# The order of VectorE's work between a router and its experts, and bf16 operands for one-hots

**Trace summary.** How to read it: one execution, slowest core, us unless ns; L and a number is a source line. 1 busy time by engine, 2 the same in 40 slices (tenths; PEclk the granted TensorE clock), 3 DMA queues, 4 the chain that set the end, 5 groups by cost and what they waited for, 6 DMA issues and landing times.

```text
span 2085.8 us, 39568 instructions; the slowest of 8 cores (2057.1 to 2085.8 us)
## 1 busy us (share of the span) xinstructions
PE 1770.8 (85%) x10530; PEld 937.0 (45%) x10530; DVE 1237.7 (59%) x2500; ACT 965.3 (46%) x1579; POOL 589.2 (28%) x821
## 2 busy tenths in 40 slices
PE   1799898898997856999889699999999929889996
PEld 0334454454443433545444255555555515444553
DVE  1563656647556534655455467666666547667775
ACT  1354556556554612433333364455554305445554
POOL 2110202112111212333333222221222114455664
PEclk9887899999999877999999899999999959999998
DMA  9745466374553782366683479779875463656410
GB/s 192 126 83 130 83 136 118 86 147 82 112 92 72 191 223 71 119 211 186 187 173 94 153 160 203 169 177 183 147 172 118 116 205 96 201 176 202 138 56 1
DMA packets 100093, 291.14 MB, mean 140 GB/s; under 512 B 30496, under 2 KB 43168, under 8 KB 97568
## 3 DMA queue, kind: packets, MB, share of 16 engines
q0 software_dynamic: 47952, 130.45, 32.9%
q1 hardware_dynamic: 51792, 157.00, 25.3%
HBM read 307.48 MB, written 141.69 MB: 215 GB/s over the span
## 4 chain that ended last, share of the span: by engine, by line
PE 66%; issue 13%; DVE 9%; SPq 4%; DMA 4%; ACT 3%; DVEq 1%; POOL 0%; POOLq 0%; ACTq 0%
PE psum L767 13%; PE psum L945 7%; PE psum L791 6%; PE psum L1047 6%; PE psum L499 6%; PE psum L1188 5%; PE psum L1171 5%; PE psum L1221 4%; PE psum L955 3%; PE psum L1021 3%; PE psum L493 3%; DMA wc<-ab_in 2%; SPq L683 2%; PE psum L1008 2%; PE psum L759 2%
## 5 line engine op out<-in xcount | busy, mean ns | idle before, releaser
L767 PE MATMUL psum<-wc,arena 128*128 x1760 | 414.1, 390 | 42.2 <-SPq L698 36.4
L767 PEld LDWEIGHTS psum<-wc,arena 128*128 128x128 bf16 x1760 | 172.6, 100 | 238.6 <-issue 68.1
L774 DVE SCALAR_TENSOR_TENSOR arena<-psum,arena 128x256 bf16<-128x256 f32 x220 | 106.1, 482 | 206.9 <-ACT arena L773 165.5
L945 PE MATMUL psum<-wc 128*128 128x512 bf16 x768 | 210.1, 406 | 0.5 <-ACT wc L948 0.5
L791 PE MATMUL psum<-wc,arena 128*128 x880 | 207.9, 379 | 1.9 <-ACT arena L782 1.9
L773 ACT ACTIVATE arena<-psum 128x256 f32<-128x256 f32 x220 | 84.3, 383 | 268.5 <-PE psum L767 223.5
L678 POOL DMA_INDIRECT arena<-scr,arena x110 | 127.5, 1159 | 280.1 <-DVE arena L796 212.3
L796 DVE TENSOR_TENSOR arena<-psum,arena 128x512 f32<-128x512 f32 x220 | 152.2, 692 | 55.9 <-PE psum L791 36.7
L1011 ACT ACTIVATE arena<-psum 128x1024 bf16<-128x1024 f32 (+1 forms) x180 | 130.4, 741 | 72.5 <-PE psum L1008 39.2
L760 ACT ACTIVATE arena<-psum 128x1024 bf16<-128x1024 bf16 x110 | 112.6, 1023 | 96.1 <-PE psum L759 89.0
L753 DVE SCALAR_TENSOR_TENSOR arena<-arena 128x1024 bf16<-128x1024 f32 x110 | 140.5, 1277 | 21.8 <-DMA arena<-scr,arena 21.8
(11 more groups left out here) (192 smaller groups left out, 3046.7 us busy)
## 6 DMA issues: line engine op xcount, KB each, us to landing
mwb<-moe_w POOLq DMA_DIRECT2D x96, 512.0 KB, 8.6
wc<-mwb SPq DMA_DIRECT2D x96, 512.0 KB, 11.1
scr<-arena SPq DMA_DIRECT2D x64, 512.0 KB, 8.6
wc<-x SPq DMA_DIRECT2D x32, 512.0 KB, 8.1
arena<-x SPq DMA_DIRECT2D x32, 512.0 KB, 5.1
wc<-scr SPq DMA_DIRECT2D x32, 512.0 KB, 7.1
arena<-scr SPq DMA_DIRECT2D x32, 512.0 KB, 9.1
wc<-ab_in POOLq DMA_DIRECT2D x8, 512.0 KB, 24.9
```

The source lines that it names most:

```text
L767: r = e.matmul(bank(q), lhsT=xT[i][:, kc, :], rhs=wsl(t, q, kc), start=(kc == 0), stop=(kc == 7))
L945: A("pe", lambda e, kc=kc: e.matmul(bank(b), lhsT=wab[q][:, kc, j * 128:(j + 1) * 128], rhs=yT[:, kc, :], start=(kc == 0), stop=(kc == 7)) ...
```

**Old kernel.**

- time, median of 3: 2072.21 us (2068.0 to 2073.86)
- the profiled execution: 2087.48 us, span of its slowest core 2085.8 us
- busy in the span: PE 85%, VectorE 59%, ScalarE 46%, GpSimd 28%
- layer 0: last router matmul to first expert matmul: 761.74 to 806.61 us
- layer 1: first expert matmul: 1715.35 us

**Reference program.**

```python
def reference(x, ...):                       # x: (8, 4096, 1024) float32
    h = x
    for layer in range(2):
        y = rmsnorm(h, norm_mix_g[layer])
        y = pool_attn_mixer(y, ...) if layer == 0 else sgu_mixer(y, ...)
        h = h + y
        h = h + hier_moe(rmsnorm(h, norm_ffn_g[layer]), ...)
    return rmsnorm(h, final_norm_g)

def hier_moe(h, ...):                        # 4 groups of 4 experts, d_expert 256
    t = h.reshape(-1, D_MODEL)
    g_logits = t @ wg_router + bg_router
    g_top, g_idx = lax.top_k(g_logits, 1)
    g_w = softmax(g_logits)[g_idx]
    e_top, e_idx = lax.top_k(router of the chosen group, 2)
    combine = two weights g_w * softmax(e_top) per token
    act = silu(t @ w_gate) * (t @ w_up) * combine
    return act @ w_down
```

**Patch.** The last stretch's router work gets priority 780, and its token weights 795, both ahead of `build_tiles` (list 800, tables 805). A bf16 copy of the row 0..127 (`iotab`) and bf16 ranks and tile numbers (`wv`, `tvb`) become the operands of the one-hot operations. Two of the closing operations of the list read PSUM directly.

```diff
-                    P.pr = base + 20
+                    P.pr = base + 20 if st < NS - 1 else 780.0
                     r3(st, p)
...
-                dv(lambda e: e.tensor_tensor(out=lw[:, st * 4:(st + 1) * 4, :], in0=cfv("iota").unsqueeze(1).broadcast_to([128, 4, 128]), in1=wv[:, :].unsqueeze(2).broadcast_to([128, 4, 128]), op=ALU.is_equal),
+                dv(lambda e: e.tensor_tensor(out=lw[:, st * 4:(st + 1) * 4, :], in0=iotab[:, :].unsqueeze(1).broadcast_to([128, 4, 128]), in1=wv[:, :].unsqueeze(2).broadcast_to([128, 4, 128]), op=ALU.is_equal),
...
                 if st == NS - 1:
-                    P.pr += 20
+                    P.pr = 795.0
...
-            px = ar(pf + "px", [128, 3, T]); ge = ...
+            px = ar(pf + "px", [128, 2, T]); tvb = ar(pf + "tvb", [128, 32], BF16); ge = ...
...
-            dv(lambda e: e.tensor_tensor(out=tv[:, :], in0=tv[:, :], in1=tv0[:, :], op=ALU.add), ["tv"] + [("tv0", l, s) for s in range(NS)], ["tv"], 32)
+            dv(lambda e: e.tensor_tensor(out=tvb[:, :], in0=tv[:, :], in1=tv0[:, :], op=ALU.add), ["tv"] + [("tv0", l, s) for s in range(NS)], ["tvb"], 32)
...
-                iT = cfv("iota")[:, 0:T]
-                dv(lambda e, k=k, q=q: e.tensor_tensor(out=ro[k][:, :, :], in0=iT.unsqueeze(1).broadcast_to([128, 8, T]), in1=tv[:, 8 * q:8 * q + 8].unsqueeze(2).broadcast_to([128, 8, T]), op=ALU.is_equal),
+                iT = iotab[:, 0:T]
+                dv(lambda e, k=k, q=q: e.tensor_tensor(out=ro[k][:, :, :], in0=iT.unsqueeze(1).broadcast_to([128, 8, T]), in1=tvb[:, 8 * q:8 * q + 8].unsqueeze(2).broadcast_to([128, 8, T]), op=ALU.is_equal),
...
-                dv(lambda e, k=k, q=q: e.tensor_tensor(out=rw[k][:, :, 1, :], in0=ro[k][:, :, :], in1=cfv("iota")[:, 8 * q:8 * q + 8].unsqueeze(2).broadcast_to([128, 8, T]), op=ALU.mult),
+                dv(lambda e, k=k, q=q: e.tensor_tensor(out=rw[k][:, :, 1, :], in0=ro[k][:, :, :], in1=iotab[:, 8 * q:8 * q + 8].unsqueeze(2).broadcast_to([128, 8, T]), op=ALU.mult),
...
-            dv(lambda e: e.tensor_copy(px[:, 0:2, :], bank(b2)[:, 0:2 * T].rearrange("p (a b) -> p a b", a=2)), [("ps", b2)], ["px"], 110)
+            dv(lambda e: e.tensor_copy(px[:, 0, :], bank(b2)[:, 0:T]), [("ps", b2)], ["px"], 55)
+            dv(lambda e: e.scalar_tensor_tensor(out=px[:, 1, :], in0=bank(b2)[:, T:2 * T], scalar=128.0, in1=px[:, 0, :], op0=ALU.mult, op1=ALU.add), [("ps", b2), "px"], [(pf + "px", 1)], 55)
...
+        A("dve", lambda e: e.tensor_copy(iotab[:, :], cfv("iota")), reads=["cf"], writes=["iotab"], n=128)
```

More of the change, by code:

```diff
@@ L405, in build_program @@
         run24 = cst("run24", [128, NB]); rk = cst("rk", [128, 32]); oh24 = cst("oh24", [128, 32, NB], BF16)
-        idx = cst("idx", [128, 2, T], I32); tab = [cst("tab%d" % l, [1, 4 * T + 4], I32) for l in range(2)]
+        idx = cst("idx", [128, 2, T], I32); tab = [cst("tab%d" % l, [1, 4 * T + 4], I32) for l in range(2)]; iotab = cst("iotab", [128, 128], BF16)
         REST = cst.segs[0][0]
@@ L454, in mk_router @@
         def mk_router(pf, l, ar, rw, dst, hT, tl, lw, tv0):
-            ri = ar(pf + "ri", [128, 2, 4], I32); wv = ar(pf + "wv", [128, 4])
+            ri = ar(pf + "ri", [128, 2, 4], I32); wv = ar(pf + "wv", [128, 4], BF16)
             NR = len(rw)
@@ L553, in r3 @@
                 dv(lambda e: e.scalar_tensor_tensor(out=wv[:, :], in0=tv0[:, st * 4:(st + 1) * 4], scalar=-128.0, in1=rks, op0=ALU.mult, op1=ALU.add), [("tv0", l, st), ("rk", st)], [n("wv")], 4)
-                dv(lambda e: e.tensor_tensor(out=lw[:, st * 4:(st + 1) * 4, :], in0=cfv("iota").unsqueeze(1).broadcast_to([128, 4, 128]), in1=wv[:, :].unsqueeze(2).broadcast_to([128, 4, 128]), op=ALU.is_equal),
-                   [n("wv"), "cf"], [("lw", l, st)], 512)
+                dv(lambda e: e.tensor_tensor(out=lw[:, st * 4:(st + 1) * 4, :], in0=iotab[:, :].unsqueeze(1).broadcast_to([128, 4, 128]), in1=wv[:, :].unsqueeze(2).broadcast_to([128, 4, 128]), op=ALU.is_equal),
+                   [n("wv"), "iotab"], [("lw", l, st)], 512)
                 if st == NS - 1:
-                    P.pr += 20
+                    P.pr = 795.0
                 dv(lambda e: e.tensor_reduce(out=V[6], in_=ex[:, :, 0:4], axis=AX.X, op=ALU.add), [n("ex")], [K[6]])
@@ L577, in build_tiles @@
             rw = [ar(pf + "rwt%d" % i, [128, 8, 2, T], BF16) for i in range(2)]; ro = [ar(pf + "rwo%d" % i, [128, 8, T], BF16) for i in range(2)]
-            px = ar(pf + "px", [128, 3, T]); ge = ar(pf + "ge", [64, NB]); gp = ar(pf + "gp", [64, 2, NB]); tv2 = ar(pf + "tv2", [64, 2]); code = ar(pf + "code", [128, 9, T])
+            px = ar(pf + "px", [128, 2, T]); tvb = ar(pf + "tvb", [128, 32], BF16); ge = ar(pf + "ge", [64, NB]); gp = ar(pf + "gp", [64, 2, NB]); tv2 = ar(pf + "tv2", [64, 2]); code = ar(pf + "code", [128, 9, T])
             def dv(fn, r, w, n=24):
@@ L604, in build_tiles @@
                 k = q % 2
-                iT = cfv("iota")[:, 0:T]
-                dv(lambda e, k=k, q=q: e.tensor_tensor(out=ro[k][:, :, :], in0=iT.unsqueeze(1).broadcast_to([128, 8, T]), in1=tv[:, 8 * q:8 * q + 8].unsqueeze(2).broadcast_to([128, 8, T]), op=ALU.is_equal),
-                   ["!cf", "tv"], ["rwo%d" % k], 8 * T)
+                iT = iotab[:, 0:T]
+                dv(lambda e, k=k, q=q: e.tensor_tensor(out=ro[k][:, :, :], in0=iT.unsqueeze(1).broadcast_to([128, 8, T]), in1=tvb[:, 8 * q:8 * q + 8].unsqueeze(2).broadcast_to([128, 8, T]), op=ALU.is_equal),
+                   ["!iotab", "tvb"], ["rwo%d" % k], 8 * T)
                 dv(lambda e, k=k: e.tensor_scalar(out=rw[k][:, :, 0, :], in0=ro[k][:, :, :], scalar1=cfv("p1"), scalar2=None, op0=ALU.mult), ["rwo%d" % k, "!cf"], [(pf + "rwt%d" % k, 0)], 8 * T)
-                dv(lambda e, k=k, q=q: e.tensor_tensor(out=rw[k][:, :, 1, :], in0=ro[k][:, :, :], in1=cfv("iota")[:, 8 * q:8 * q + 8].unsqueeze(2).broadcast_to([128, 8, T]), op=ALU.mult),
-                   ["rwo%d" % k, "!cf"], [(pf + "rwt%d" % k, 1)], 8 * T)
+                dv(lambda e, k=k, q=q: e.tensor_tensor(out=rw[k][:, :, 1, :], in0=ro[k][:, :, :], in1=iotab[:, 8 * q:8 * q + 8].unsqueeze(2).broadcast_to([128, 8, T]), op=ALU.mult),
+                   ["rwo%d" % k, "!iotab"], [(pf + "rwt%d" % k, 1)], 8 * T)
                 for j in range(8):
@@ L614, in build_tiles @@
                       reads=[("lw", l, blk // 4), (pf + "rwt%d" % k, 0), (pf + "rwt%d" % k, 1)], writes=[("ps", b2)], n=128)
-            dv(lambda e: e.tensor_copy(px[:, 0:2, :], bank(b2)[:, 0:2 * T].rearrange("p (a b) -> p a b", a=2)), [("ps", b2)], ["px"], 110)
-            dv(lambda e: e.tensor_scalar(out=px[:, 2, :], in0=px[:, 0, :], scalar1=0.0, scalar2=8192.0, op0=ALU.is_equal, op1=ALU.mult), ["px"], [(pf + "px", 2)], 55)
-            dv(lambda e: e.scalar_tensor_tensor(out=px[:, 1, :], in0=px[:, 1, :], scalar=128.0, in1=px[:, 0, :], op0=ALU.mult, op1=ALU.add), ["px"], ["px"], 55)
-            dv(lambda e: e.scalar_tensor_tensor(out=idx[:, l, :], in0=px[:, 1, :], scalar=-1.0, in1=px[:, 2, :], op0=ALU.add, op1=ALU.add), ["px", (pf + "px", 2)], [("idx", l)], 55)
+            dv(lambda e: e.tensor_copy(px[:, 0, :], bank(b2)[:, 0:T]), [("ps", b2)], ["px"], 55)
+            dv(lambda e: e.scalar_tensor_tensor(out=px[:, 1, :], in0=bank(b2)[:, T:2 * T], scalar=128.0, in1=px[:, 0, :], op0=ALU.mult, op1=ALU.add), [("ps", b2), "px"], [(pf + "px", 1)], 55)
+            dv(lambda e: e.tensor_scalar(out=px[:, 0, :], in0=px[:, 0, :], scalar1=0.0, scalar2=8192.0, op0=ALU.is_equal, op1=ALU.mult), ["px"], ["px"], 55)
+            dv(lambda e: e.scalar_tensor_tensor(out=idx[:, l, :], in0=px[:, 1, :], scalar=-1.0, in1=px[:, 0, :], op0=ALU.add, op1=ALU.add), ["px", (pf + "px", 1)], [("idx", l)], 55)
             P.pr = pr0 + 5
```

**After the run.** New time over old: 0.9948, so faster.

Against the kernel before, the kernel after took 0.9948 of the time (95% interval 0.9932 to 0.9964): 10.8 us less, with 7.5 to 14.1 us in the interval, on a median before of 2073.4 us. The median of its own runs is 2066.08 us. (The medians take in disturbed executions, the ratio leaves them out.)

A forecast was written before the change was run, and what follows sets the result against it. Every engine waits on VectorE between a layer's last router and first expert tile. Savings of 2.3 us in layer 0 and 5.2 us in layer 1, together 7.5 of 2072.2 us, gave 2064.5 us, range 2057 to 2071.

The forecast's parts named there:

- the tables: Slots and codes on VectorE, 777.70 to 782.43 us in layer 0, ahead of the last ranks; moving them behind the list shortens the path.
- the store of the token weights: Goes out at 794.26 us in layer 0; the first gather waits for it, 3.7 us after the list; would land during list-making.
- the gain row g1: Layer 0: its load must wait for the tables' end, near 795.1 us; first normalization at about 800.3 us, gaining only 2.3 us.
- The prediction's sum: List ends near 791.5 us, gather 5.2 us earlier; layer 1 keeps 5.2 us, layer 0 2.3 us, together 7.5 us.
- the chain of small operations ahead of the list's four quarters: VectorE work before the list's quarters: chain start 5.3 us, ranks and one-hot 2.9 us, weights 2.1 us.
- The start of the list's chain: First term of the sum for the list's end on VectorE: 5.3 us.
- ranks and one-hot: Term of the sum for the list's end, on VectorE ahead of the list's quarters: 2.9 us.
- the token weights: Term of the sum for the list's end, the weights' small operations now ahead of the list: 2.1 us.
- The bf16 operands: One-hot operations on VectorE: no gain counted; an f32 compare of 440 elements takes 0.61 us and broadcast operands stay.
- The other side: Late tables hold back SyncE's tokens and TensorE's slot registers, or slow gathers; first matmul about 1 us later a layer: 2074 us.

**Why the prediction was right.**

**The main cause.** The kernel became 10.8 us faster (7.5 to 14.1) because VectorE's work between a layer's last counts and its first gather is in another order: the last stretch's ranks and token weights ahead of the token list, the tables behind it. With the order alone changed, and the old operands, the kernel took 0.9954 of the time before (0.992 to 0.9987); with the operands alone 0.9989 (0.9959 to 1.0019). The stretch in front of the experts, in which TensorE has only the small matmuls of list and tables, fell from 35.2 to 31.9 us in layer 0 and from 35.0 to 28.5 us in layer 1, 9.8 us together.

**Which waits it took away.** The prediction named two: the store of the token weights, for which the first gather waited, and the tables, which stood ahead of the list. Both were there. With the tables alone put back ahead of the list, the first gather of layer 1 started 24.0 us behind the counts, against 19.6 us with the whole change and 25.2 us before. So the tables are worth 4.4 us there. (A kernel with only the tables moved and the store still late was not run.) The early store, less the token weights that now stand ahead of the list, is worth 1.2 us to the gather's start: the store's wait of 2.6 us is gone (list to gather 3.6 us before, 1.0 us now, each from the start of the list's last operation), but the list ends 1.4 us later for it. In TensorE's idle stretch of layer 1, as a mean over the cores, the tables are worth 4.2 us (32.7 less 28.5) and the rest 2.3 us (35.0 less 32.7).

**Layer 0 keeps only half.** The prediction said that the gain row g1 shares room with the tables, so that its load must wait for their end and the normalization for the load. It did: the wait in front of the first normalization went from the gather to the gain row's load, 27.2 us behind the counts where layer 1 has 23.8. With that row alone in other room the normalization came at 24.0 us and layer 0's stretch fell from 31.9 to 28.3 us. A transfer that had slack took over as soon as the chain beside it got shorter. The reason given was only half of it, however: the row lies over scratch of the list too. With the tables put back ahead of the list its load went out no sooner, 21.8 us behind the counts as with the whole change, now held by the list's last matmuls: it goes when both are through, in whichever order they stand. Before, it stood in SyncE's queue behind the late store and went out at 22.7 us, so the change brought it forward by only 0.9 us.

**The sizes.** The prediction's sum was 2.3 us for layer 0 and 5.2 us for layer 1, 7.5 us together; the traces show 3.3 and 6.5 us. The main term at fault is the chain of small operations ahead of the list's four quarters: taken as 11.0 us from the counts, it measured 10.0 us (752.26 to 762.29 us), so the list and the gain row's load came about 1 us sooner. The start of the list's chain took what was counted (5.3 us); ranks and one-hot took 2.45 us in place of 2.9, the token weights 1.78 in place of 2.1, the counts' end 0.46 in place of 0.7. In layer 1 the time from the first gather's start to the normalization fell too, which the prediction did not count: as a mean over the cores from 5.7 us, when the gain rows' loads of 512 KB each went out 2 us ahead of the gather, to 4.9 us, when they went out 10 us ahead. With the operands alone changed and the loads still late it was 5.7 us; in the other three kernels with early loads (the order alone, the tables ahead of the list, the gain row in other room) it was 4.7 to 5.0 us. That the loads slowed the gather fits all six kernels, but no run moved them alone.

**The bf16 operands.** The prediction gave them nothing, and no run shows a gain from them that is clear of noise: alone they gave a ratio of 0.9989, with 1 inside its interval, and with the order changed as well the idle stretches were at most 0.2 us shorter than with the order alone (31.9 and 28.5 us, against 32.0 and 28.7 us). The one-hot of 512 elements took 692 ns before and after, and that of 440 elements kept its time, here from one line's instructions after the change (minimum, median, maximum in ns):

```profile
L606 DVE TENSOR_TENSOR arena<-arena x8: 609/612/618, 762.3 to 1672.5; 128x440 bf16<-128x440 bf16 x8
```

Before, with f32 operands, the median was 610 ns. The Trainium skill says in "Vector Engine (DVE) Microarchitecture Reference", section 5.1 on performance modes, that a two-source operation with 2-byte operands, one of which is a single element read 16 times, ran at one result per cycle. The trace agrees: here each rank or tile number is read 128 or 55 times, and 440 results took 612 ns, no faster than with f32. A one-source operation of the same size between bf16 tensors (line 608) took 340 ns.

**The other side.** The prediction's way to no gain was that late tables would hold back SyncE's tokens and TensorE's slot registers, or slow the gathers beside them. The first did not happen: with the gain row in other room, the first expert weight load came 28.0 us behind the counts, 4.0 us after the first normalization began, as before the change (30.6 and 34.6 us). Nor did the second to any extent that matters: in layer 1 the first gather took 4.9 us to the normalization with the tables beside it and 4.7 us with the tables ahead of the list, as means over the cores.

**What was not settled.** The two profiled spans differ by 32.1 us, of which 19.7 us are a mixer that ran at a mean granted clock of 0.80 from 100 to 200 us of the profiled execution before, with TensorE busy for 96% of it, and at 1.00 after. With operands and addresses of before, the run with only the order changed was through with that mixer on the same core at 752.9 us, the whole change at 752.3 us, the kernel before at 772.0 us. Why the clock was lower there, these runs do not tell.

**What to carry to other kernels.**

Where everything waits for one engine's serial chain, look at what each consumer needs first, and put the rest behind it: a small store that a later gather waits for belongs as early as its data allow, tables that are read microseconds later belong last. Then ask of each transfer that goes out in the same stretch what it waits for. A buffer laid over the scratch of the chain inherits the end of that scratch's last reader, whichever piece of work that is: here the load went out at 21.8 us with the tables behind the list and with the tables ahead of it, and only other room freed it. Judge such a change by the stretch itself, not by the spans of two profiled executions, which here differed by three times as much.

**What was not expected of the hardware.**

A tiny operation of VectorE took twice as long in one place: the last one of the tables (two elements, line 649) took 0.30 to 0.34 us on all eight cores in layer 0 after the change (on the slowest core at 773.84 us, while GpSimd issued the second gather, 773.20 to 774.22 us), and 0.15 us before and with the tables ahead of the list, where no gather ran beside it. A gather beside it is not enough, though: in layer 1 after the change it took 0.15 us at 1679.64 us, inside the second gather's issue as well (1678.75 to 1679.77 us), and in layer 0 the one-element operation of line 647 took 0.15 us at 773.52 us, beside the same gather. What lengthens it stays open. It cost nothing here that the stretches show.
